# Pacing of background cache copies by the other large transfers in a hybrid decoder layer

### What does this kernel compute?

```python
h = rms_norm(x, norm_pre)
z = jnp.einsum('btd,de->bte', h, w_in)
q, k, v, g_att, c_a, c_b, g_conv = jnp.split(z, SPLIT_POINTS, axis=-1)
att = attend(q, k, v)              # 12 heads x 128; patterns (128,1), (512,4), (2048,16)
u = c_a * jax.nn.sigmoid(c_b)
c = depthwise_causal_conv(jnp.concatenate([conv_prefix, u], axis=1), conv_dw_w, conv_dw_b)
c = jnp.einsum('btc,ce->bte', jax.nn.silu(layer_norm(c, ...)), conv_pw_w) + conv_pw_b
mix = jnp.concatenate([att * jax.nn.silu(g_att), c * jax.nn.silu(g_conv)], axis=-1)
y = x + rms_norm(jnp.einsum('bte,ed->btd', mix, w_out), norm_post)
# the cache comes back shifted by the 4 new rows:
new_kv_sample = jnp.concatenate([buf, kvs], axis=1)[:, kvs.shape[1]:]
```

### What was edited?

`copy_rate` now also clears what was counted so far. `other_load(mb)` takes `every * mb / 1.18` columns off the count at each load of a weight unit (2.1), an attention table (0.5) and a quarter of the output weights (2.1). The rates are new. `bias(0)` and `bias(1)` stand ahead of `load_tiles()`, the cache work of pair 0 is woven in from 0.2 of the pair on, and the transposes of the conv branch (`cache_rows`, `tail`) of channel block 0 to 2 come after the first product of the next block.

```diff
     def copy_rate(every):
         pace["every"] = every
+        pace["cost"] = 0
+    def other_load(mb):
+
+        pace["cost"] -= pace["every"] * mb / 1.18
...
             need = slot_free[j]
+            other_load(2.1)
             w = add("w", j=j, u=u, need=need, ...)
...
         if hd < 12:
+            other_load(0.5)
             s = add("T", hd=hd, after=T_free[hd % 2] + x_end)
...
     for it in range(NT + 3):
-        if it == 8:
-            copy_rate(14000)
+        if it == 4:
+            copy_rate(5000)
+        if it == 7:
+            copy_rate(0)
...
         for cc in range(4):
-            out += long(cb(cc, 0), cb(cc, 1)) + short(cb(cc, 2), 736) + long(ca(cc, 0), ca(cc, 1)) + short(ca(cc, 2), 736)
-            out += short(cache_rows(cc)) + short(tail(cc))
-        return out
+            out += long(cb(cc, 0))
+            if cc:
+                out += short(cache_rows(cc - 1)) + short(tail(cc - 1))
+            out += long(cb(cc, 1)) + short(cb(cc, 2), 736) + long(ca(cc, 0), ca(cc, 1)) + short(ca(cc, 2), 736)
+        return out, short(cache_rows(3)) + short(tail(3))
...
         def f():
+            other_load(2.1)
             w = add("wo", half=half, q=q, after=after)
...
-    copy_rate(22500)
-    load_tiles()
+    copy_rate(11200)
     bias(0)
     bias(1)
+    load_tiles()
...
-            weave(F + V, (A, 0, cut), (after_A, cut, 1), (DD, 0.08 if p == 0 else 0, 1))
+            weave(F + V, (A, 0, cut), (after_A, cut, 1), (DD, 0.2 if p == 0 else 0, 1))
...
-            ci = conv_in()
+            ci, ci_end = conv_in()
...
-            F += ci
+            F += ci + ci_end
...
-    copy_rate(11800)
+    copy_rate(9000)
...
-    M += [ln(0), lambda: copy_rate(12000), taps[0](1), ...]
+    M += [ln(0), lambda: copy_rate(11800), taps[0](1), ...]
```

More of the change, by code:

```diff
@@ L1209, in build @@
     M += [taps[cc](2) for cc in range(4)]
-    M += [ln(0), lambda: copy_rate(12000), taps[0](1), taps[1](1), taps[2](1), taps[3](1)]
+    M += [ln(0), lambda: copy_rate(11800), taps[0](1), taps[1](1), taps[2](1), taps[3](1)]
     M += [gp_load, out_begin]
```

### What does the profiler show before the change?

One profiled execution on the slowest core, in us unless ns is written; L12 is line 12 of the kernel. 1 busy time (PEld: TensorE's weight loads), 2 busy tenths in 40 slices (PEclk: granted clock), 3 DMA queues, 4 the chain that ended last, 5 costly groups with the idle time before them and its releaser, 6 DMA issues.

```text
span 1144.8 us, 24181 instructions; the slowest of 8 cores (1131.0 to 1144.8 us)
## 1 busy us (share of the span) xinstructions
PE 1016.0 (89%) x8622; PEld 665.5 (58%) x8712; DVE 495.5 (43%) x908; ACT 417.4 (36%) x840; POOL 202.4 (18%) x353
## 2 busy tenths in 40 slices
PE   4698969968999899999998989989895899999997
PEld 2576537756567757676666757765553544444442
DVE  3355223624354433544353425443243545565333
ACT  4356434422444234433443334323231212453121
POOL 2004210024001520043002500052010111001110
PEclk9899989998999999999999999989897999999999
DMA  9769999999989998999999988999998759369997
GB/s 238 185 198 251 219 216 199 231 232 284 222 239 224 266 227 246 201 270 241 231 219 244 256 209 230 234 248 219 219 205 224 155 125 182 98 193 233 233 220 251
DMA packets 148378, 252.44 MB, mean 221 GB/s; under 512 B 17283, under 2 KB 117475, under 8 KB 144116
## 3 DMA queue, kind: packets, MB, share of 16 engines
q0 software_dynamic: 32080, 108.07, 47.5%
q1 hardware_dynamic: 102469, 128.79, 39.8%
q10 hardware_dynamic: 13712, 14.04, 3.9%
HBM read 214.92 MB, written 122.07 MB: 294 GB/s over the span
## 4 chain that ended last, share of the span: by engine, by line
PE 54%; DMA 30%; SPq 6%; issue 4%; DVE 3%; ACT 2%; ACTq 1%; DVEq 0%; POOLq 0%; POOL 0%
DMA kv<-ckv 19%; PE bank L1323 18%; PE bank L1320 11%; PE bank L1515 8%; DMA kvs<-kv 6%; PE bank L1452 4%; SPq L1278 3%; PE bank L1521 3%; DMA wbf<-win 2%; DMA kvo<-st 2%; PE bank L1368 2%; PE bank L1414 1%; PE bank L1480 1%; SPq L1264 1%; DMA xt<-xo 1%
## 5 line engine op out<-in xcount | busy, mean ns | idle before, releaser
L1323 PE MATMUL bank<-hTo,wbf 128*128 128x512 bf16 (+1 forms) x1676 | 285.2, 318 | 7.7 <-DVE sg L1679 2.3
L1323 PEld LDWEIGHTS bank<-hTo,wbf 128*128 128x128 bf16 x1728 | 130.3, 100 | 138.2 <-issue 26.7
L1320 PE MATMUL bank<-wbf,hTo 128*128 128x256 bf16 x1536 | 187.5, 283 | 10.4 <-DMA wbf<-win 9.2
L1320 PEld LDWEIGHTS bank<-wbf,hTo 128*128 128x128 bf16 x1536 | 154.3, 102 | 34.2 <-issue 11.3
L1932 POOL DMA_DIRECT2D kvs<-ckv x96 | 53.8, 561 | 566.3 <-PE bank L1323 262.0
L1780 DVE SCALAR_TENSOR_TENSOR bank<-bank,Tt 128x512 f32<-128x512 f32 (+2 forms) x132 | 84.8, 648 | 92.5 <-PE bank L1344 49.5
L1621 ACT ACTIVATE Pt<-bank 128x512 bf16<-128x512 f32 (+2 forms) x132 | 73.6, 558 | 99.5 <-DVE bank L1780 96.6
L1320 PE MATMUL bank<-wbf,hTc 128*128 128x256 bf16 x768 | 92.2, 281 | 0.0
L1654 ACT ACTIVATE v<-kv 128x256 bf16<-128x256 f32 x168 | 59.8, 410 | 78.0 <-DMA kv<-ckv 72.1
L1323 PE MATMUL bank<-hTc,wbf 128*128 128x512 bf16 x363 | 82.8, 379 | 3.2 <-DVE hTc L1749 1.3
L1791 DVE RECIPROCAL ad<-ad 128x256 f32<-128x256 f32 x48 | 83.4, 1742 | 0.2
(11 more groups left out here) (165 smaller groups left out, 1288.8 us busy)
## 6 DMA issues: line engine op xcount, KB each, us to landing
kvs<-ckv POOLq DMA_DIRECT2D x96, 576.0 KB, 10.2
wbf<-win POOLq DMA_DIRECT2D x60, 512.0 KB, 12.5
kv<-ckv SPq DMA_DIRECT2D x96, 256.0 KB, 11.3
kvs<-kv SPq DMA_DIRECT2D x96, 256.0 KB, 9.8
kv<-ckv SPq DMA_DIRECT2D x144, 128.0 KB, 8.6
kvo<-st ACTq DMA_DIRECT2D x48, 256.0 KB, 8.4
kvs<-kv SPq DMA_DIRECT2D x96, 128.0 KB, 9.3
V<-Vn POOLq DMA_DIRECT2D x168, 64.0 KB, 7.4
```

Of the source, the lines that this page charges most:

```text
L1320: ins = h.matmul(bk(s.b)[0:n, dst:dst + 256], src[:, k, t0:t0 + n], wbf[w.j][:, k, :], start=(k == 0), stop=(k == 15), skip_group_check=many)
L1323: ins = h.matmul(bk(s.b)[:, dst:dst + n], wbf[w.j][:, k, coff:coff + 128], src[:, k, t0:t0 + n], start=(k == 0), stop=(k == 15), skip_grou ...
```

### What were the times without the change?

| | |
|---|---|
| time, median of 3 runs | 1147.37 us (1140.67 to 1157.14) |
| profiled execution, its time | 1146.37 us |
| its span, the slowest core (all cores) | 1144.8 us (1131.0 to 1144.8) |
| TensorE busy | 1016.0 us, 89% of the span |
| VectorE, ScalarE, GpSimd busy | 495.5, 417.4, 202.4 us |
| moved by DMA | 252.44 MB |

### Did it help?

New time over old: 1.0237, so slower.

The change makes the kernel slower: 1175.03 us (median of 4 runs, 1165.39 to 1180.69) beside 1146.51 us for the kernel before, a ratio of 1.0237 with a 95% interval of 1.0187 to 1.0287; the loss is clear, but whether it is over 2% the interval leaves open. The profiled execution took 1180.69 us, the longest of the four; its slowest core spans 1179.1 us, the others 1144.8 and up.

What follows compares the result with a forecast made beforehand. TensorE, busy 1016 of 1144.8 us, was taken as the bound, so only its waits could shrink: 10 (first cache wait) + 4 (other cache waits) + 4 (uf) - 4 (x tiles) - 3 (extra copies) = 11 us, giving 1137 us, range 1122 to 1151.

Steps and rivals of the forecast that it cites:

- the total up to 900 us stays near 60: what is gained is the free 7.5 us: Copies issued up to 900 us stay near 60 in number; the gain is unused DMA time at 30 to 60 us and better placement.
- 3 more where the pairs get an extra copy: Attention pairs, about 10 copies each in place of 9: 3 us lost where the DMA engines are full.
- 10 us for the first cache wait: Pair 0: TensorE's first wait for a cache tile, about 10 us, goes, as tiles land sooner and are used later.
- 4 of the 11.6 us for uf: Conv transposes: 4 us saved of TensorE's 11.6 us wait for uf, whose slow last transposes don't move in the program.
- Six early copies cost 4 us at the x tiles: Start-up: six copies from some 45 to 62 us compete with x tiles, for which TensorE already waits 15.9 us; 4 us lost.
- the way to a slower kernel that the prediction named: Start-up: six copies hold up x tiles, later start squeezes pair 0's tiles; 10 us added, 1157 us; slower by over 2%: 0.04.

### Why was the prediction wrong?

The forecast was 1137 us, 10 less than before; measured were 1175 us, 28.5 more (ratio 1.0237, 1.0187 to 1.0287).

**The main cause.** The change puts copies of the cache where the DMA engines are full, or where nothing comes after to hide them, and takes them from stretches where they had cost nothing. With all 96 copies back behind their old products and everything else as changed, the kernel takes 0.9914 of the time before. By the ratios the places alone cost 3.2% (1.0237 against 0.9914), some 37 us. On the mean core of one execution of each it is 27 us: 23 by the end of pair 4, 8 after the last matmul, less 5 that the last pair gives back. There are two parts.

- *The attention.* Start-up lost 4 of 8 copies and the last pair 3 of 7; pairs 0 to 4 got 53 in place of 46. Their DMA share was already 0.96 to 1.01 in the windows from 200 to 700 us (the lines below this list are from the kernel before: stretch, length, busy time of five engines, clock, DMA share, GB/s), so what is added comes out as waits for cache tiles: 66.6 us on the mean of the cores after 35.1 (70.2 after 47.1 on the slowest). With the other parts of the change in place, the table of head 11 (the last attention table, a mark near the end of pair 4) was asked for at 720 us with 46 copies in pairs 0 to 4, at 735 with 50, and with 53 at 740 when they were evenly spaced and at 748 when they were bunched between the loads: 3 to 4 us a copy. Two other kernels, both bunched and timed in a group of their own, had it at 715 us with 46 and at 736 with 53, 3 us a copy. TensorE's work is the same (1017.1 us busy on the mean of the cores after 1015.0; on the slowest 1025.9 after 1016.0, where the trace of before lacks 90 of 8712 matmuls).
- *The end.* The last copies stand behind the last output products, product 258 of 258 in place of 255. From the last matmul to the end of the span it takes 21.9 us in place of 11.6 on the mean of the cores, and a wait of 12.8 us for a copy is the last thing. With the last rate 10500, which ends the copies at product 253, the drain was 14.9 us; with four copies fewer at the end it was 10.7, and no core's last wait was for a copy. On the slowest cores it went from 8.4 to 25.1 us.

```profile
300.00:400.00 100.00, 94.00 (x925) 70.91 (x933) 42.89 (x91) 39.18 (x84) 21.20 (x37) 0.97 0.96 240
400.00:500.00 100.00, 95.72 (x925) 67.18 (x933) 44.99 (x100) 41.40 (x88) 14.25 (x25) 0.98 0.96 225
500.00:600.00 100.00, 95.03 (x906) 67.68 (x916) 45.07 (x93) 39.39 (x82) 21.83 (x38) 0.97 1.00 244
600.00:700.00 100.00, 90.44 (x844) 66.07 (x851) 37.42 (x85) 37.53 (x77) 24.67 (x42) 0.97 0.97 240
```

**The step that failed: "the total up to 900 us stays near 60: what is gained is the free 7.5 us".** The step says that the number of copies issued up to 900 us doesn't change, so that only their better place counts. The number did stay (61 and 61), but it is the wrong sum. In none of the kernels does a core ask for its first table and cache tile before 125 us, whether start-up has 4 copies or 8: up to there start-up is held by its own chain. Some tile loads do go sooner without the copies (the fifth tile transfer is asked for at 136 to 144 us on the eight cores, where it was 137 to 153), but the changed kernel transposes no tile before 170 us, and by then the seven buffers are full. So taking the copies out of 75 to 150 us bought TensorE nothing; it left the engines idle (share 0.72 and 0.60 where it had been 1.03 and 1.01, on the slowest core 20 us unused), and the copies came back in the attention, where they wait in line. The engines' free 7.5 us from 30 to 60 were indeed filled, and 20 free ones made later. When the 8 start-up copies were put back with the attention unchanged, start-up ended at 130 us as with 4, and the marks of the attention came 3 to 5 us later, less than the 15 us by which one program differs between groups.

**The term mis-sized: "3 more where the pairs get an extra copy".** These are the 3 us that the prediction put down for more copies in pairs with full DMA engines. One extra copy a pair at 2.9 us would have been 15 us by the prediction's own price, not 3. The count was also off: 7 more in pairs 0 to 4 in place of 5, since a pair's 205,824 columns earn 18.4 copies at the new rate and not 17.6, and 8 are taken back. By the trace 7 times 3 to 4 us are 21 to 28; the last pair gives about 5 back (from 167 to 162 us with 3 copies fewer).

**What was left out: the end.** The range had no term for the drain. It could have been counted from the diff: 35 copies stand behind the attention in both kernels, but two fewer with the gates and two more with the output product, so the last moved from product 255 to the very last. It cost 10 us on the mean core and 17 on the slowest.

**"10 us for the first cache wait".** The prediction expected TensorE's wait for the first cache tile to go, about 10 us. Right for that wait: the slowest core waited 10.0 us for its first cache tile, at 166 us, and in the changed kernel no core waits over 2 us for its own. The total gain has another part as well. The kernel with only the non-copy parts gains 0.9%, about 10 us, and its profiled execution is 14 us ahead of the kernel before at the end of pair 0, 7 at the conv. The prediction took it from the later start of the cache work. The timelines show also that the bias table, which had stood behind the tile loads until 158 us, is asked for at 129, and waits of 13.5 to 17.9 us at the first value product on five cores are gone. The slowest core, on which the prediction was built, hadn't that wait (longest 2.5 us). No run separates the two, nor the conv transposes from either.

**"4 of the 11.6 us for uf", as the last transposes don't move.** The prediction expected to save 4 of the 11.6 us that TensorE's transposes of the conv branch's input (uf) wait, taking the slow ones for the last. The wait was read at the wrong place. It stood at the third of the four blocks' transposes, which do move; the fourth waited 0.3 us. On the slowest core of the kernel before:

```profile
864.09 0.43 PE L1439 MATMUL bank<-identf,ccr 30*128 30x30 f32 x4
876.07 0.38 PE L1444 MATMUL bank<-identf,uf 128*46 128x128 f32 x1 [11.56 <-DVE uf L1711]
```

VectorE, which makes uf, was waiting for late cache tiles then (8.6 us in three waits from 863.9 to 873.1 us). All 11.6 went, with the copies at their old places too (0.3 us left), but the late tiles stayed: in the changed kernel seven of the eight cores wait 11.0 to 14.9 us for a cache tile between 862 and 882 us. How much the move is worth in the total no run shows.

**"Six early copies cost 4 us at the x tiles".** The prediction feared that copies early in start-up delay the tiles of x. There were four copies, not six, asked for from 34 to 59 us. TensorE's waits for x tiles (for hb) are 15.3 to 21.3 us on the 8 cores after 15.6 to 21.2: no cost. So the way to a slower kernel that the prediction named, x tiles held up by early copies, isn't what happened either.

**What stays open.** Whether the bunching costs. With the old numbers it doesn't (ratio 0.9928 beside 0.9914). With 57 copies in the attention, spacing them evenly brought 1.0066 in place of the changed kernel's 1.0237, and the attention ended 11 us sooner; part of that may lie between groups of runs, since the same program's attention has differed by 15 us between them. But within one group too, 57 bunched copies took 1.0142 with a drain 10 us shorter, and the attention ended 14 us later. So at 57 copies bunching may add to the number's price: 4 us a copy bunched beside 3 evenly spaced, by single executions of that group, while the two bunched kernels of the other group gave 3. A reading that fits, not shown, is that the tiles' seven buffers ride out a bunch as long as the average leaves room. The split of the loss is by stages of one profiled execution each. The drain isn't set by the last copy's product alone: it was 14.9 us with the last of the copies behind product 253 and 24 of them among the output products, and 11.6 to 13.7 in three kernels with 23 and the last behind 255.

A rule of the Trainium skill fits the attention's part: the page DMA: Bandwidth & Descriptors, section Rules for kernel authors, says that transfers issued from SyncE, ScalarE and GpSimd all run on the same 16 DMA engines and interleave. The trace agrees: copies asked for by GpSimd lengthen the waits for tiles that SyncE loads; the stage grows by 3 to 4 us for each copy.

### What carries over to other kernels?

When background transfers are moved, draw up a table of transfers by stage, before and after, and beside each stage its DMA share and whether the bound transfers could start any earlier. A copy that leaves a stretch whose next loads are gated by buffers frees nothing, and in a full stretch each costs its whole engine time (here 3 to 4 us for 0.576 MB). Place a fixed amount of background work from the end backwards: let the last one be issued about as long ahead of the last compute as it takes to land, and check at which product it stands, and how many stand close ahead of it, after every change of rate.

### What did the runs show of the hardware?

The price of a copy among others was 3 to 4 us of the stage where the queue's own share gave 2.9. Near the end of the changed kernel, with the DMA share at 0.82 from 1151 to 1179 us, the last copy of the slowest core was asked for at 1151.2 us, and SyncE's wait for it ended at 1176.3, 25 us later, while the median landing of a copy on the slowest core of the kernel before is 10.2 us and the longest 32.6:

```profile
DMA to landing us min/median/max: 3.9/10.2/32.6
```

The share of HBM between cores bears on such numbers: the Trainium skill, in HBM Reference, section Specifications (TRN2), has two cores share a domain's bandwidth, with about 358 GB/s for each. Here the slowest core moved 228 to 245 GB/s in the windows from 200 to 700 us of the changed kernel, its engines' share at 0.96 to 1.01. Copies both read and write HBM: counted so, it moved 286 GB/s over the whole span. No run here turns off the neighbour, so how much of the wait is the engines' and how much the memory's isn't shown.
